# Expert products of a mixture-of-experts layer: full-precision products replaced by three products of rounded parts, split on chip for each block

## The edit

Every operand of an expert product is split into a rounded part (fp32r) and the rest, and a product becomes three: first times first, rest times first, first times rest. ScalarE rounds, VectorE subtracts. The weights are split for every block anew, in six half matrices ("pieces", 128 x 2048 each) that go through a ring of three places; the rows and the hidden values are split as they come out of PSUM. TensorE's order for block b is: first half of its gate product, turning of the hidden values of block b-1, second half of the gate, the down product of block b-1 (with the turning of the rows of block b+1 in its midst), then the up product of b. The result is copied out of PSUM by ScalarE. Gate, up and down weights have counters of their own, and each is loaded again when the last block of its expert has been split. Rows are gathered two blocks ahead. The zeros are written by GpSimd's queue at the beginning of the attention stage, to all 64 blocks. The buffer of the output projection's weights moves to the other side of SBUF, and is freed before the routing.

```diff
+        zeros = sb("zeros_d", [P, D_MODEL])
+        zeros_set, zeroed = sem("d_zeros_set"), sem("d_zeroed")
...
             @block.gpsimd
             def _(pool):
+                pool.memset(zeros[:, :], 0.0).then_inc(zeros_set, 1)
+                pool.wait_ge(zeros_set, 1)
+                with pool.Fori(0, N_BLOCKS) as b:
+                    pool.dma_start(tile_rows(dr["y"], b), zeros[:, :]).then_inc(zeroed, 16)
                 with pool.Fori(0, TILES // 2) as i:
                     for j in range(2):
                         pool.wait_ge(finished, pair(i, j, H - 1) + 3)
...
                         pool.dma_start(tile_rows(dr["o_att"], i * 2 + j), o_out[:, j, :]).then_inc(stored[j], 16)
                 for j in range(2):
                     pool.wait_ge(stored[j], 16 * (TILES // 2))
+                pool.wait_ge(zeroed, 16 * N_BLOCKS)
             @block.tensor
             def _(pe):
...
-BT_SLOT, BT_EVEN, BT_ODD, BT_UPTO, BT_STORES = range(5)
...
-W_DMAS = 3 * 16
+BT_SLOT, BT_EVEN, BT_ODD, BT_UPTO, BT_FREED, BT_STORES = range(6)
...
+W_DMAS = 16
 def route(nc, top, dr, logits, dest, gate, table):
...
+                link(ts(cmp[:, 2, :], incl[0:1, :], 2.0, 2.0, ALU.mult, ALU.add))
+                link(dve.tensor_copy(table[:, BT_FREED, 0:N], cmp[:, 2, :]))
...
         self.gate, self.up = sb("w_gate_slots", [P, 2, KD * FF]), sb("w_up_slots", [P, 2, KD * FF])
         self.down = sb("w_down_slots", [P, 2, KF * D_MODEL])
-        self.loaded = Event(top, "g_weights", W_DMAS)
-    def load(self, sp, e, j):
-        for buf, name, k in ((self.gate, "w_gate", KD), (self.up, "w_up", KD), (self.down, "w_down", KF)):
...
-            sp.dma_start(buf[:, j, :].rearrange("p (k n) -> p k n", k=k), src).then_inc(self.loaded[j], 16)
+        self.gate_in, self.up_in, self.down_in = (Event(top, f"g_{n}_in", W_DMAS) for n in ("gate", "up", "down"))
+    def load(self, sp, which, e, j):
...
+        sp.dma_start(buf[:, j, :].rearrange("p (k n) -> p k n", k=k), src).then_inc(landed[j], 16)
     def load_first(self, sp):
         for e in range(2):
...
+            for which in range(3):
+                self.load(sp, which, e, e)
 def experts(nc, top, dr, table, weights):
...
+    PIECE = KD * FF // 2
+    RING = 3
+    KG, KH = KD // 2, KF // 2
+    MAX_PAIRS = (N_BLOCKS - 2) // 2
+    def place(b, x):
+        return (x if isinstance(b, int) and b == 0 else 4 + x) % RING
+    def number(b, x):
+        return x if isinstance(b, int) and b == 0 else b * 6 + (x - 2)
...
         rows = sb("rows", [P, 2, D_MODEL])
...
+        w_first, w_rest = sb("w_piece_first", [P, RING, PIECE], F32R), sb("w_piece_rest", [P, RING, PIECE], F32R)
+        rT_first, rT_rest = sb("rows_T_first", [P, 2, KD, P], F32R), sb("rows_T_rest", [P, 2, KD, P], F32R)
+        sg, hid = sb("silu_gate", [P, FF]), sb("hidden", [P, FF])
+        hT_first, hT_rest = sb("hidden_T_first", [P, KF, P], F32R), sb("hidden_T_rest", [P, KF, P], F32R)
+        y = sb("y_block", [P, 3, D_MODEL])
         pt = ps("rows_turned", [P, KD, P])
...
+        pg, ph, pu = ps("gate_psum", [P, FF]), ps("hidden_turned", [P, KF, P]), ps("up_psum", [P, FF])
         py = ps("down", [P, 2, 512])
...
+        first_block = lambda b: isinstance(b, int) and b == 0
+        gated = lambda b: (used, number(b, 1) + 1)
+        upped = lambda b: (used, number(b, 3 if first_block(b) else 5) + 1)
+        downed = lambda b, x=3: (used, number(b + 1, x) + 1)
+        made = lambda ready, b, n: (ready.sem, b * 2 + (2 + n))
+        def last_block(eng):
+            return eng.value_load(table[0:1, BT_STORES, 2:3], min_val=31, max_val=N_BLOCKS - 2)
+        of_parity = lambda b, j: b * 8 + (16 - 8 * j)
+        def block_loop(eng, last, body):
+            for b in (1, 2):
+                body(b, b % 2)
+            with eng.Fori(1, MAX_PAIRS) as i:
                 for j in range(2):
...
+                    b = i * 2 + (j + 1)
+                    with eng.If(b < last + 1):
+                        body(b, 1 - j)
+        at_block = lambda b: slice(b, b + 1) if isinstance(b, int) else bass.ds(b, 1)
+        entry = lambda eng, row, b, low, high: eng.value_load(table[0:1, row, at_block(b)], min_val=low, max_val=high)
         with nc.Block() as block:
             @block.sync
             def _(sp):
...
                 with sp.Fori(1, N_EXPERTS // 2) as i:
                     for j in range(2):
...
+                        freed = sp.value_load(table[0:1, BT_FREED, bass.ds(i * 2 + (j - 2), 1)], min_val=2, max_val=2 * N_BLOCKS + 2)
+                        for which, ready in enumerate((gate_ready, up_ready, down_ready)):
+                            sp.wait_ge(ready.sem, freed)
+                            weights.load(sp, which, i * 2 + j, j)
+                for landed in (weights.gate_in, weights.up_in, weights.down_in):
+                    for j in range(2):
+                        sp.wait_ge(landed[j], W_DMAS * (N_EXPERTS // 2))
...
             @block.gpsimd
             def _(pool):
...
+                def gather(b, j, k):
+                    if not (isinstance(b, int) and b < 2):
+                        pool.wait_ge(*turned.now(b - 2))
                     pool.dma_start(ids[:, j, :], tile_rows(dr["slot_token"], b)).then_inc(ids_in[j], 16)
...
+                    pool.wait_ge(ids_in[j], k)
...
                     pool.indirect_dma_start(rows[:, j, :], None, dr["h2"], bass.IndirectOffsetOnAxis(ap=ids[:, j, :], axis=0)).then_inc(gathered[j], 16)
...
+                for b in range(2):
+                    gather(b, b, 16)
+                block_loop(pool, last_block(pool), lambda b, j: gather(b + 1, 1 - j, of_parity(b + 1, 1 - j)))
             @block.scalar
             def _(act):
...
+                def counts_in(b):
+                    return entry(act, BT_EVEN, b, 16, 1024), entry(act, BT_ODD, b, 16, 1024)
+                def landed(arrived, counts):
+                    for j in range(2):
+                        act.wait_ge(arrived[j], counts[j])
+                def split(b, x, raw, slot, part):
+                    if not (first_block(b) and x < RING):
+                        act.wait_ge(used, number(b, x) + (1 - RING))
+                    src = raw[:, slot, part * PIECE:(part + 1) * PIECE].rearrange("p a n -> p (a n)")
+                    act.activation(w_first[:, place(b, x), :], src, ACT.Copy).then_inc(w_rounded, 1)
+                def rows_first(b, j):
+                    act.wait_ge(*turned.now(b))
+                    if not (isinstance(b, int) and b < 2):
+                        act.wait_ge(*upped(b - 2))
+                    act.activation(rT_first[:, j, :, :], pt[:, :, :], ACT.Copy).then_inc(rT_rounded.sem, 1)
+                def hidden_first(b):
+                    act.wait_ge(*hid_turned.now(b))
+                    if not first_block(b):
+                        act.wait_ge(*downed(b - 1))
+                    act.activation(hT_first[:, :, :], ph[:, :, :], ACT.Copy).then_inc(hT_rounded.sem, 1)
+                def silu(b):
+                    act.wait_ge(*gated(b))
+                    act.wait_ge(*hid_ready.last(b))
+                    act.activation(sg[:, :], pg[:, :], ACT.Silu).then_inc(silued.sem, 1)
+                def output(b, k, x=3):
+                    act.wait_ge(*downed(b, x))
+                    act.activation(y[:, k, :], py[:, :, :].rearrange("p a n -> p (a n)"), ACT.Copy).then_inc(y_ready.sem, 1)
+                def store(b, k, landed_at):
+                    act.wait_ge(*y_ready.now(b))
+                    act.dma_start(tile_rows(dr["y"], b), y[:, k, :]).then_inc(landed_at, 16)
+                slot_of = lambda b: bass.ds(entry(act, BT_SLOT, b, 0, 1), 1)
+                rows_first(0, 0)
+                slot, counts = slot_of(0), counts_in(0)
+                landed(weights.gate_in, counts)
+                for x in range(2):
+                    split(0, x, weights.gate, slot, x)
+                landed(weights.up_in, counts)
+                split(0, 2, weights.up, slot, 0)
+                rows_first(1, 1)
+                split(0, 3, weights.up, slot, 1)
+                silu(0)
+                def body(b, j):
+                    now, counts = slot_of(b), counts_in(b)
+                    landed(weights.gate_in, counts)
+                    split(b, 0, weights.gate, now, 0)
+                    split(b, 1, weights.gate, now, 1)
+                    before = slot_of(b - 1)
+                    landed(weights.down_in, counts_in(b - 1))
+                    split(b, 2, weights.down, before, 0)
+                    hidden_first(b - 1)
+                    split(b, 3, weights.down, before, 1)
+                    silu(b)
+                    landed(weights.up_in, counts)
+                    split(b, 4, weights.up, now, 0)
+                    rows_first(b + 1, 1 - j)
+                    split(b, 5, weights.up, now, 1)
+                    if not isinstance(b, int):
```

(207 more changed lines are left out.)

14 lines of the change are left out of this document (1 added, 13 removed).

## What the kernel has to compute

```python
def one_block(args):
    xb, e = args                                    # xb: 128 x 1024
    hid = jax.nn.silu(xb @ w_gate[e]) * (xb @ w_up[e])   # w_gate, w_up: 1024 x 512
    return hid @ w_down[e]                          # w_down: 512 x 1024

y_buf = lax.map(one_block, (x_buf.reshape(n_blocks, ROUTE_BLOCK, D), block_expert)).reshape(-1, D)
y = y_buf[dest] * gate_sorted[:, None].astype(h.dtype)
out = jnp.zeros((T, D), h.dtype).at[tok_sorted].add(y)
```

## Where the time went without the edit

| | us |
|---|---|
| time before, median of 3 runs | 3904.23 (3903.12 to 3906.21) |
| span of the profiled execution | 3902.4 |
| expert stage, from 2733 to 3790 us of that span | 1057 |
| TensorE (PE) busy in that stretch | 1039.4 |
| VectorE (DVE) busy in it | 156.0 |
| ScalarE (ACT) busy in it | 123.2 |
| granted TensorE clock in it | 0.99 of full speed |
| mean DMA rate in it | 234 GB/s |

### One profiled run, no edit

The page is one execution under the profiler, slowest core; times in us unless marked ns, Lnnn a source line. Parts: engine busy times, 40 slices in busy tenths (PEclk is TensorE's granted clock), DMA queues, the critical chain, the costliest instruction groups (busy, mean ns, idle before and its releaser), DMA issues. The chain is left out here.

```text
span 3902.4 us, 58055 instructions
## 1 busy us (share of the span) xinstructions
PE 3433.8 (88%) x18780; PEld 2646.0 (68%) x18781; DVE 1800.3 (46%) x3340; ACT 1436.9 (37%) x3219; POOL 510.0 (13%) x597
## 2 busy tenths in 40 slices
PE   7996888499999979999999988991999999999980
PEld 5775777399999978888888864550566556565640
DVE  4555555444444438888888863433111111111116
ACT  4433454333333327777777761220011111111112
POOL 0110000244444420000000000003100000000003
PEclk9997999699999989999999998995999999999995
DMA  4224222311211221000000006330555797657728
GB/s 146 105 89 134 81 81 75 99 55 56 78 54 56 78 59 54 17 14 17 17 17 12 11 24 252 142 145 14 206 197 212 258 323 277 251 209 261 264 109 319
DMA packets 285860, 475.09 MB, mean 122 GB/s; under 512 B 65557, under 2 KB 137621, under 8 KB 284202
## 3 DMA queue, kind: packets, MB, share of 16 engines
q1 hardware_dynamic: 258234, 384.09, 28.4%
q0 software_dynamic: 20736, 65.07, 4.9%
q10 hardware_dynamic: 6768, 24.64, 2.0%
HBM read 358.39 MB, written 115.39 MB: 121 GB/s over the span
## 5 line engine op out<-in xcount | busy, mean ns | idle before, releaser
L1267 PE MATMUL scores<-kT,qT_tile 128*128 128x512 f32 x1024 | 357.2, 431 | 29.3 <-ACT probs L1426 27.9
L1357 DVE TENSOR_REDUCE row_max<-scores 128x1 f32<-128x512 f32 x512 | 350.2, 686 | 63.3 <-PE scores L1267 60.0
L1434 ACT ACTIVATE probs_T<-probs_turned 128x512 fp32r<-128x512 f32 x512 | 295.4, 613 | 167.5 <-PE probs_turned L1281 167.5
L1368 DVE TENSOR_TENSOR probs_T<-probs_turned,probs_T 128x512 fp32r<-128x512 f32 x512 | 341.9, 684 | 32.3 <-ACT probs_T L1434 25.2
L1292 PE MATMUL pv<-probs_T,v_parts 128*128 128x256 f32 x2080 | 353.1, 292 | 0.2
L1426 ACT ACTIVATE probs<-scores,minus_max 128x512 f32<-128x512 f32 x512 | 344.5, 693 | 5.5 <-DVE minus_max L1363 5.5
L2021 PE MATMUL gate_psum<-w_gate_slots,rows_T 128*128 x752 | 333.5, 596 | 9.8 <-DMA w_down_slots<-in_w_down 7.2
L2040 PE MATMUL down<-w_down_slots,hidden_T 128*128 x752 | 338.3, 592 | 0.0
L2027 PE MATMUL up_psum<-w_up_slots,rows_T 128*128 x1504 | 332.3, 379 | 0.0
L1281 PE MATMUL probs_turned<-ident_d,probs 128*128 128x128 f32 x2048 | 316.4, 277 | 11.4 <-DVE probs_T L1368 5.5
L2027 PEld LDWEIGHTS up_psum<-w_up_slots,rows_T 128*128 128x128 f32 x1504 | 285.8, 190 | 58.9 <-issue 22.5
(11 more groups left out here) (379 smaller groups left out, 5792.4 us busy)
## 6 DMA issues: line engine op xcount, KB each, us to landing
w_gate_slots<-in_w_gate SPq DMA_DIRECT2D x32, 2048.0 KB, 10.3
w_up_slots<-in_w_up SPq DMA_DIRECT2D x32, 2048.0 KB, 15.2
w_down_slots<-in_w_down SPq DMA_DIRECT2D x32, 2048.0 KB, 19.6
scratch_y<-y_block ACTq DMA_DIRECT2D x47, 512.0 KB, 4.0
scratch_tok<-features_by_token SPq DMA_DIRECT2D x12, 1024.0 KB, 5.1
scratch_feat<-features SPq DMA_DIRECT2D x12, 1024.0 KB, 4.5
scratch_y<-zeros_g SPq DMA_DIRECT2D x17, 512.0 KB, 5.4
x_in<-in_x SPq DMA_DIRECT2D x16, 512.0 KB, 3.9
```

Source lines behind the costliest of these rows:

```text
L1267: ins = pe.matmul(sc[:, c, :], qT[:, j, h, :], kT[:, h // GROUP, part, c * 512:(c + 1) * 512], start=part == 0, stop=part == 1)
L1357: own.mark(dve.tensor_reduce(peak[:, h % 2, c:c + 1], sc[:, c, :], AX.X, ALU.max))
L1368: dve.tensor_tensor(part_of(h, 1, c), tr[:, c % TB, :, :], part_of(h, 0, c).bitcast(F32), ALU.subtract).then_inc(parts_ready.sem, 1)
L1434: act.activation(part_of(h, 0, c), tr[:, c % TB, :, :], ACT.Copy).then_inc(first_ready.sem, 1)
```

## Forecast, written ahead of the run

TensorE sets the expert stage's pace; after the change ScalarE and VectorE come level with it, with waits on the ring of three pieces. 3904 - 127 + 25 = 3802 us; predicted 3800 us, range 3745 to 3860 us.

## Measured

New time over old: 1.0082, so slower.

| | before | after |
|---|---|---|
| time, median, us | 3905.22 (3903.12 to 3907.46) | 3939.86 (3928.44 to 3943.38) |
| span of the profiled execution | 3902.4 | 3926.9 |
| first turned rows of the expert stage, at | 2736.3 | 2745.0 |
| last store of the expert stage, at | 3787.1 | 3814.7 |
| from the one to the other | 1050.8 | 1069.7 |

The changed kernel takes 1.0082 of the time before, with a 95% interval of 1.0066 to 1.0099: slower by 0.8%, where a gain of 104 us was forecast. The profiled execution is the shortest of those timed; its 24.5 us over the one before are 8.7 us ahead of the expert stage, 18.9 us in it, and 3.1 us less behind it.

A forecast was written before the change was run, and what follows sets the result against it.

The forecast's parts named there:

- TensorE would need 16.4 us a block for its 72 products: Expert stage: 72 rounded products at 0.228 us each take 5.0 us less a block, 235 us over 47 blocks if nothing else bound.
- ScalarE and VectorE would come to 16 to 17 us each: Expert stage: six added splits bring both engines level with TensorE; about 19.5 us a block against 22.2, 127 us gained.
- The strongest way to a slower kernel: Expert stage: ScalarE's chain takes 24 us a block, giving about 3990 us; chance of a slower kernel 0.06.
- Runs of experts with one block would wait for their weights: Expert stage: a single-block expert needs some 22.7 us of DMA, so loads end last in such runs; 20 us lost.
- Filling and emptying the longer pipeline: Ends of the expert stage's block loop: 5 us taken off the gain.
- The zeros would change little under the attention stage: Zeros written under the attention stage, where TensorE is the limit and DMA is light, change little; no size given.

## Review

### Why the prediction was wrong

The main cause: in the changed kernel ScalarE starts every block with three reads of the block table by its sequencer, 2.3 us in which it does no work, and since ScalarE makes the first piece of the gate's weights, VectorE and then TensorE wait for it, 3.2 us ahead of each gate product. With the same reads made later in the block, while ScalarE is busy with splits already in its queue, the kernel took 3794.58 us, 145 us less than the changed kernel and 0.9715 of the kernel before; with the reads done twice at the start it took 4056.13 us, 116 us more.

- *TensorE would need 16.4 us a block for its 72 products, 5 us less, or 235 us in all.* Right in kind and too large. With the reads moved, TensorE was busy for 868 us in the stage, 171 us less than before: the 21.4 us from which the 5 us were taken are a sum of busy times that overlap one another, while from start to start the products of one block took 21.0 us before and 16.9 us with the reads moved. In the changed kernel the clock took more of it back. In the block that begins at 3041.9 us the engine had been idle for 3.03 us; from 3042.9 to 3046.0 us the granted clock was 0.50, the 1.2 GHz level, and the products started 0.43 us apart instead of 0.23. The Trainium skill ("TensorE: Matmul & The Clock Gate", Wait — 56ns, not 53.3ns?) has 426.7 ns for 512 columns at the lower level and 215.7 ns at the higher; the trace agrees with the first and is 6% longer at the second. The next block began after an idle time of 3.04 us and kept the full clock. The rows give a stretch, its length, the busy times of TensorE, its weight loads, VectorE, ScalarE and GpSimd, then the granted clock, the DMA share and GB/s; the last two are the whole expert stage, in the changed kernel and with the reads moved:

```profile
3042.90:3046.00 3.10, 3.10 (x9) 2.36 (x8) 3.10 (x3) 0.12 (x1) 0.00 (x0) 0.50 1.04 402
3047.00:3061.00 14.00, 14.00 (x66) 11.34 (x65) 8.71 (x5) 9.18 (x8) 1.53 (x2) 1.00 0.78 290
3065.00:3075.00 10.00, 10.00 (x51) 8.29 (x51) 9.05 (x6) 6.01 (x6) 0.00 (x0) 1.00 0.59 205
...
2745.00:3815.00 1070.00, 911.15 (x3956) 722.03 (x3956) 751.82 (x424) 664.78 (x472) 95.64 (x93) 0.94 0.63 222
...
2746.00:3680.00 934.00, 868.29 (x3956) 689.94 (x3956) 749.47 (x424) 666.96 (x472) 110.79 (x93) 0.98 0.71 254
```

By the granted clock from 1.1 to 4.0 us after the first gate product, it fell in 27 of 46 blocks of the changed kernel, which began after 2.6 to 3.6 us of idle time (the first after 6.6); the other 19 began after 2.6 to 3.5 us, so that the length of the stall alone does not tell which. With the reads doubled it fell in all 46, after 4.3 us and more; with the reads moved only in the first, again after 6.6 us, and not after the 0.7 to 1.2 us of the others. The same products then kept TensorE busy for 868 us instead of 911: 43 us of clock that the stall had cost, beside the 94 us of the stall itself. Together that is the 137 us by which the stage became shorter.

- *ScalarE and VectorE would come to 16 to 17 us each, level with TensorE, and the period to 19.5 us.* This is the step that failed. The busy times were no longer than forecast (14.1 us of ScalarE and 16.0 us of VectorE a block); what was put at nothing is the time of ScalarE's sequencer, 2.3 us a block for three reads during which the engine stands still. It cannot be seen in the busy time of any engine, and in the kernel before such reads stood on TensorE's queue, whose idle time ahead of all gates was 9.8 us. The period was 22.29 us, that of the kernel before (22.2), so the loop gained nothing at all. Without the reads at that place it was 19.29 us.

The forecast of 3800 us is near the 3794.58 us of the kernel with the reads moved, and that is partly luck: its period was as forecast, but the wait for weights did not come, and the ends of the pipeline and the zeros cost more.

- *The strongest way to a slower kernel was a ScalarE chain of 24 us a block, with its waits, a second load of the activation table and the loop's branches.* The engine was right, the items were wrong: one load of an activation table is seen in the whole stage, and the branch between two blocks takes about 0.1 us.

- *Runs of experts with one block would wait for their weights, 20 us.* Wrong. The weights were sized by their landing time before, 320 GB/s; when asked for more, the DMA engines gave 358 GB/s, and with the reads moved the blocks from 3030 to 3230 us, nearly all of experts with one block, took 19.1 to 19.5 us like all others.

- *Filling and emptying the longer pipeline would cost 5 us.* Too little: with 46 periods of 22.29 us in a stage of 1069.7 us, 44 us are left, which is one block more and 22 us; in the kernel before 47 blocks of 22.2 us leave 7 us of 1050.8. The ends of the pipeline cost about 15 us.

- *The zeros would change little under the attention stage, where TensorE is the limit and DMA is light.* With the zeros alone moved, the kernel before took 3917.09 us, 1.0027 of its time, and its attention stage 912 us instead of 900. DMA is light there on average but not at the stage's beginning, where TensorE now waits 5.1 us for its query tokens, and the drain that closes the stage took 5.2 us longer. In the changed kernel the experts begin 8.7 us later. With that and the pipeline's ends, a loop that gained nothing became a kernel that is 0.8% slower.

### What to carry to other kernels

When an engine that was half idle is made a link of the cycle that sets a loop's period, count its sequencer too: reads of tables into registers, stores that it issues, branches. The profile shows them only as idle time ended by "issue" (with the reads doubled, it named another engine), so ask for the instructions of the lines that read registers. Place such reads where work already in the queue keeps the engine busy: the same three reads cost 2.3 us behind a wait for the engine's own last result, and left no idle time of the engine behind splits that were still running. A stall of TensorE costs more than its length when the granted clock falls behind it: here 94 us of stall drew 43 us of slower products after them, though not in every block.

### What was not expected of the hardware

A read of one table entry into a register, with its arithmetic and check, held ScalarE's queue for 0.8 us on average (2.3 us for three), and a single load took 0.27 to 0.88 us. GpSimd's drain at the end of a stage grew from 1.37 to 6.60 us with 64 more transfers issued from its queue in the stage, 600 us after the last of these can have been under way.
